# Causal mask of the forgetting attention moved from TensorE to GpSimd, diagonal groups dealt between full ones

### What is the reference?

```python
u = rmsnorm(h, pre_norm_g)
proj = u @ w_in            # latents, q/k/v of the forgetting branch, gates
o_mla = causal_block_attention(q_m, k_m, v_mla, MLA_SCALE)
y_mla = (o_mla * silu(z_mla)) @ w_br_mla
cum = cumsum(log_sigmoid(f_logit + fox_forget_b))
o_fox = causal_block_attention(fq, fk, fv, FOX_SCALE, cum)   # logit[t,s] += cum[t] - cum[s]
y_fox = (o_fox * silu(z_fox)) @ w_br_fox
mixed = (sigmoid(gate_a) * y_mla + sigmoid(gate_b) * y_fox) @ w_out
h = h + rmsnorm(mixed, post_norm_g)
# in the attention: s = where(key_pos <= query_pos, s, -inf); softmax; @ v
```

### What was edited?

For the forgetting pairs alone: the mask matmul is left out and GpSimd sets the exponentials above the diagonal to zero in PT after ScalarE has written them; the plan has a "mask" entry behind the score of the group that follows, and the value matmul waits for the select instead of the exponential. The groups with a diagonal are dealt one by one between the full ones (full, diagonal, full, ...) in place of coming last. The product with the gates goes from GpSimd to VectorE, behind the normalization. The latent pairs keep their form.

```diff
-def score_groups(M):
+def score_groups(mla, M):
...
+    if mla:
+        return groups
+
+    plain, masked = [g for g in groups if not g[-1][3]], [g for g in groups if g[-1][3]]
+    out = []
+    while plain or masked:
+        out += plain[:1] + masked[:1]
+        plain, masked = plain[1:], masked[1:]
+    return out
+
+def selected(G):
+    return not G.mla and G.blocks[-1][3]
...
                     plan.append(("score", G))
+                    if unmasked:
+                        plan.append(("mask", unmasked.pop(0)))
+                    if selected(G):
+                        unmasked.append(G)
                     if len(late) == 3:
                         plan.append(("value", late.pop(0)))
...
-                          start=True, stop=(not diag))
-            if diag:
+                          start=True, stop=(not diag or not G.mla))
+            if diag and G.mla:
                 t = te.matmul(ST[s][:, j, 0:128], lhsT=ident_bf[:, :], rhs=maskneg[:, :], start=False, stop=True)
...
-        qt.wait_ge(exp_done, G.n)
+        if selected(G):
+            qt.wait_ge(pool_done, ("mask", G.n))
+        else:
+            qt.wait_ge(exp_done, G.n)
...
+        if not G.mla:
+            tok = slice(G.M * 512, (G.M + 1) * 512)
+            qv.wait_ge(dve_done, ("norm",) + key)
+            qv.wait_ge(dve_done, sz[G.M])
+            ve.tensor_tensor(out=OGB[orow, G.pair, tok], in0=TMP[orow, :], in1=SZ[orow, tok], op=ALU.mult).then_inc(*dve_done.up(("og",) + key))
...
+    def pool_mask(G):
+
+        P = PT[G.n % 4][:, len(G.blocks) - 1, 0:128]
+        qg.wait_ge(exp_done, G.n)
+        ge.affine_select(out=P, in_=P, pattern=[[1, 128]], compare_op=ALU.is_ge, fill=0.0, base=0, channel_multiplier=-1).then_inc(*pool_done.up(("mask", G.n)))
+
+        qg.wait_ge(pool_done, ("mask", G.n))
```

More of the change, by code:

```diff
@@ L90, in score_groups @@
         i += k
-    return groups
+    if mla:
[8 more added lines that the diff above has]
+    return not G.mla and G.blocks[-1][3]
 K_TOK = {0: [(0, 512), (512, 512), (1024, 128)]}
@@ L209, in attention_plan @@
     late = []
+    unmasked = []
     for at, (mla, pair) in enumerate(heads):
@@ L212, in attention_plan @@
             items = items_of(at, M)
-            groups = score_groups(M)
+            groups = score_groups(mla, M)
             total, work = columns(items), 2 * sum(g[0][1] * len(g) for g in groups)
@@ L230, in attention_plan @@
             place(items, 1 << 30)
+    for G in unmasked:
+        plan.append(("mask", G))
     for G in late:
@@ L682, in tensor_program @@
         tensor_branch(0, freed)
-        qt.wait_ge(pool_done, ("og", False, 7, 1, 3))
+        qt.wait_ge(dve_done, ("og", False, 7, 1, 3))
         tensor_branch(1, freed)
@@ L901, in vector_proj @@
             if (p.i, 1) in sz:
-                qv.wait_ge(pool_done, sz[p.i, 1])
+                qv.wait_ge(*sz[p.i, 1])
             qv.wait_ge(act_done, ("tanh", u))
@@ L934, in vector_norm @@
         if ("tmp", G.head) in sz:
-            qv.wait_ge(pool_done, sz["tmp", G.head])
+            qv.wait_ge(*sz["tmp", G.head])
         ve.transpose(out=RT[drow, :], in_=OP[G.slot_o][drow, :]).then_inc(*dve_done.up(("rt0",) + key))
@@ L943, in vector_norm @@
         ve.tensor_tensor(out=TMP[orow, :], in0=OP[G.slot_o][orow, :], in1=RT[drow, :], op=ALU.mult).then_inc(*dve_done.up(("norm",) + key))
-        sz["tmp", G.head] = sz[G.M, G.head] = ("og",) + key
+        sz["tmp", G.head] = sz[G.M, G.head] = (pool_done if G.mla else dve_done, ("og",) + key)
+        if not G.mla:
[3 more added lines that the diff above has]
+            ve.tensor_tensor(out=OGB[orow, G.pair, tok], in0=TMP[orow, :], in1=SZ[orow, tok], op=ALU.mult).then_inc(*dve_done.up(("og",) + key))
     def vector_attention(sz):
@@ L1117, in pool_attention @@
                     turn = pool_next_weights(it, turn)
+            elif what == "mask":
+                pool_mask(it)
             elif what == "value" and it.last:
@@ L1122, in pool_attention @@
                     turn = None
-                pool_gated(it, sz[it.M])
+                if it.mla:
+                    pool_gated(it, sz[it.M])
     def pool_next_weights(p, turn):
@@ L1141, in pool_next_weights @@
         return turn
+    def pool_mask(G):
[3 more added lines that the diff above has]
+        qg.wait_ge(pool_done, ("mask", G.n))
     def pool_gated(G, z):
-        og = OGA if G.mla else OGB
         rows = slice(0, 64) if G.head == 0 else slice(64, 128)
@@ L1150, in pool_gated @@
         qg.wait_ge(dve_done, z)
-        if G.mla and G.pair == 2:
+        if G.pair == 2:
             qg.wait_ge(tk_saved, "all")
-        ge.tensor_tensor(out=og[rows, G.pair, tok], in0=TMP[rows, :], in1=SZ[rows, tok], op=ALU.mult).then_inc(*pool_done.up(("og",) + key))
+        ge.tensor_tensor(out=OGA[rows, G.pair, tok], in0=TMP[rows, :], in1=SZ[rows, tok], op=ALU.mult).then_inc(*pool_done.up(("og",) + key))
         qg.wait_ge(pool_done, ("og",) + key)
```

### What did one profiled run look like?

The page is one execution under the profiler, slowest core; times in us unless marked ns, Lnnn a source line. Parts: engine busy times, 40 slices in busy tenths (PEclk is TensorE's granted clock), DMA queues, the critical chain, the costliest instruction groups (busy, mean ns, idle before and its releaser), DMA issues.

```text
span 2031.9 us, 35319 instructions; the slowest of 8 cores (2024.9 to 2031.9 us)
## 1 busy us (share of the span) xinstructions
PE 1908.5 (94%) x11787; PEld 977.1 (48%) x11787; DVE 962.8 (47%) x1666; ACT 1344.4 (66%) x1827; POOL 351.6 (17%) x441
## 2 busy tenths in 40 slices
PE   4779899999999999999999999999999999999997
PEld 3544444444444444555555555565555554444443
DVE  7876566565546656443434334343434342212226
ACT  4648688888888888767676767667676768311122
POOL 5841010111101111001010101010110111102434
PEclk9879899999999999999999999999999999999999
DMA  6610000000000000001010101000010101225234
GB/s 189 186 42 10 16 11 1 10 1 10 5 6 10 1 11 2 11 4 22 3 22 3 22 3 22 3 13 11 9 16 4 22 2 22 42 39 97 42 112 199
DMA packets 26735, 63.78 MB, mean 31 GB/s; under 512 B 3584, under 2 KB 8000, under 8 KB 26496
## 3 DMA queue, kind: packets, MB, share of 16 engines
q0 software_dynamic: 14896, 23.43, 7.7%
q1 hardware_dynamic: 11664, 38.09, 5.8%
HBM read 74.65 MB, written 9.19 MB: 41 GB/s over the span
## 4 chain that ended last, share of the span: by engine, by line
PE 83%; ACT 6%; DVE 5%; issue 4%; DMA 2%; POOL 1%; ACTq 0%; DVEq 0%; SPq 0%; POOLq 0%
PE ST L588 24%; PE OP L605 21%; PE PJ L560 6%; PE PJ L555 6%; PE PJ L539 5%; ACT ARENA L748 4%; PE ST L651 3%; PE ST L653 3%; PE PJ L564 3%; ACT FLr L748 1%; PE PJ L653 1%; PE OP L653 1%; PE OP L651 1%; PE PJ L651 1%; PE ST L591 1%
## 5 line engine op out<-in xcount | busy, mean ns | idle before, releaser
L748 ACT ACTIVATE ARENA<-ST 128x1024 bf16<-128x1024 f32 (+3 forms) x1056 | 897.7, 869 | 293.8 <-PE ST L588 188.3
L588 PE MATMUL ST<-ARENA 128*128 128x512 bf16 (+7 forms) x2112 | 572.6, 346 | 21.7 <-ACT FLr L748 7.6
L785 DVE CAST ARENA<-PJ 64x512 bf16<-64x512 f32 (+3 forms) x594 | 326.0, 567 | 440.5 <-PE PJ L555 137.3
L605 PE MATMUL OP<-ARENA 128*128 128x512 bf16 (+3 forms) x1584 | 428.1, 346 | 0.0
L748 ACT ACTIVATE FLr<-ST 128x1024 bf16<-128x1024 f32 (+3 forms) x352 | 305.5, 868 | 96.4 <-PE ST L588 54.1
L588 PEld LDWEIGHTS ST<-ARENA 128*128 128x128 bf16 (+1 forms) x2112 | 181.1, 98 | 251.9 <-issue 129.8
L605 PEld LDWEIGHTS OP<-ARENA 128*128 128x128 bf16 x1584 | 145.0, 97 | 141.7 <-issue 2.2
L1153 POOL TENSOR_TENSOR OGBf<-TMP,ARENA 64x512 bf16<-64x512 f32 x64 | 73.6, 1150 | 673.2 <-DVE TMP L943 673.2
L1153 POOL TENSOR_TENSOR OGAf<-TMP,ARENA 64x512 bf16<-64x512 f32 x64 | 73.6, 1150 | 574.8 <-DVE TMP L943 573.5
L560 PE MATMUL PJ<-WBIG,uT 128*128 128x128 bf16 x2112 | 150.3, 219 | 0.1
L560 PEld LDWEIGHTS PJ<-WBIG,uT 128*128 128x128 bf16 x2112 | 133.3, 97 | 33.8 <-issue 1.8
(11 more groups left out here) (205 smaller groups left out, 2002.5 us busy)
## 6 DMA issues: line engine op xcount, KB each, us to landing
OGAf<-xl SPq DMA_DIRECT2D x24, 512.0 KB, 4.9
WBIG<-w_grp POOLq DMA_DIRECT2D x48, 256.0 KB, 3.6
out<-ARENA SPq DMA_DIRECT2D x16, 512.0 KB, 2.7
uT<-xl SPq DMA_DIRECT2D x13, 512.0 KB, 11.1
ARENA<-xl SPq DMA_DIRECT2D x12, 512.0 KB, 4.9
WBIG<-w_bra POOLq DMA_DIRECT2D x8, 256.0 KB, 4.2
TKreg<-w_brf POOLq DMA_DIRECT2D x8, 256.0 KB, 4.2
TKreg<-w_grp POOLq DMA_DIRECT2D x8, 256.0 KB, 4.9
```

Source lines behind the costliest of these rows:

```text
L588: t = te.matmul(ST[s][:, j, 0:n], lhsT=key_block(G, blk)[0:rows, :], rhs=QX[G.head][0:rows, G.M * 512 + off:(G.M + 1) * 512], start=True, ...
L605: t = te.matmul(OP[G.slot_o][:, off:512], lhsT=value_block(G, blk), rhs=PT[G.n % 4][:, j, 0:n], start=(G.first and j == 0), stop=(G.last a ...
L748: ae.activation(out=PT[it.n % 4][:, 0:ng, 0:it.width], in_=ST[it.n % 2][:, 0:ng, 0:it.width], func=AF.Exp, scale=float(MLA_SCALE if it.mla ...
L785: ve.tensor_copy(out=out, in_=in_).then_inc(*dve_done.up(*event))
```

### How fast was the old version?

| | before |
|---|---|
| time, median of 3 runs | 2103.74 us (2031.31 to 2280.82) |
| the profiled execution, its own time | 2032.94 us |
| its span, slowest core | 2031.9 us |
| PE / ACT / DVE / POOL busy over the span | 94% / 66% / 47% / 17% |
| 1300 to 1500 us: PE / ACT / DVE / POOL busy | 197.99 / 140.56 / 84.80 / 22.86 us |
| 1500 to 1700 us: PE / ACT / DVE / POOL busy | 198.33 / 139.14 / 81.39 / 18.33 us |
| granted TensorE clock, 1300 to 1700 us | 1.00 |
| mask matmuls, both branches | 512, recorded 219 ns each |
| normalizing product on VectorE, 64x512 | 688 ns each |

### Did it help?

Run time stayed within half a per cent, down by 0.35%.

The median time after is 2025.51 us (2024.19 to 2163.75), before 2150.68 us (2031.31 to 2297.64); both hold executions in which one die ran at a lower granted clock, and all that follows rests on executions without it. There the ratio is 0.9965, 95% interval 0.9954 to 0.9976: some 7 us are gained, of 20 forecast.

What follows compares the result with a forecast made beforehand. The prediction took TensorE to set the time in the forgetting pairs. From 2032.9 us it took 13 for mask matmuls and 7 for the dealing, with nothing added for select or product: 2013 us, range 1990 to 2090.

Steps and rivals of the forecast that it cites:

- full groups between narrow ones remove half of the waits at the ends of heads: Ends of 64 heads, forgetting pairs: about 0.24 us wait each, 15 us at most; dealing counted on for half, 7 us.
- every mask matmul taken out shortens the run by its 0.05 us: Diagonal groups of the forgetting pairs: 256 mask matmuls removed from TensorE, about 0.05 us each, 13 us saved.
- the select hides: Between exponential and value matmul: a 0.29 us GpSimd select and two hand-overs fit in 1.7 us, adding nothing.
- The way to the other side that was named: GpSimd's queue: selects behind weight issues and projection waits delay 256 value groups 0.3 us each, adding 77; slower over 2%: 0.08.
- the product on VectorE is free: Behind the normalization: 64 products of about 0.69 us, 44 us on half-idle VectorE, delay only projection copies with a second buffer.
- the sign that TensorE sets the time: Forgetting pairs, 1300 to 1700 us: TensorE's records cover 396 of 400 us, so matmul columns taken out shorten the run.

### Why was the prediction wrong in size?

**The outcome and its main cause.** The kernel became 0.35% faster, about 7 us, where 20 us were forecast (13 from the mask matmuls, 7 from the dealing, nothing for the rest). TensorE's columns fell by 13.7 us in the forgetting stage, as computed, but its waits there rose from 24.6 to 31.8 us in place of falling by 7. Nearly all of them, 29.3 us, are of score matmuls for exponentials, and 23.1 us of these stand where no projection matmul fills TensorE's time between two scores of one buffer. There the chain from a score over its exponential to the next score in the same buffer sets the pace, and both steps of the forecast misread it.

**The step that failed: full groups between narrow ones remove half of the waits at the ends of heads, 7 us, and make none.** With the dealing alone the stage took 866.2 to 866.4 us on the eight cores against 863.7 to 864.0, 2.4 us more, and waits before scores rose from 24.0 to 26.7 us. The wait that the forecast rested on, 0.24 us of a score for an exponential at the start of the next head, was real, but such waits stood at 39 of the 64 heads and were 9.5 us in all, not 15. The dealing cut them to 5.4 us, 4.1 less in place of 7; the largest, before tile 1, stayed, as tile 0 has one full group and keeps its order. It also cut the waits before diagonal groups inside a head, from 10.4 to 0.3 us. But those before full groups, for which the forecast had put nothing, rose from 4.2 to 21.1 us. A wait arises wherever TensorE has less to do than the chain takes. An exponential of a full group took 1.02 us, and from the end of its scores' columns to the next score in its buffer most such waits ended 1.48 or 1.54 us later. At the end of tile 1 TensorE had for this time two value matmuls of a narrower group, two score matmuls of 128 columns and two value matmuls of 512, 0.85 us in all. Dealt, a narrow group between full ones leaves TensorE as short of work as before, in other places. Spreading the projections further cut waits before scores from 29.3 to 22.8 us, which bears this out, though the stage gained only 1.2 us by it, as projections then waited 3.9 us for their bank and the granted clock fell to 0.50 for 3.4 us on seven cores.

**The step that was mis-sized: every mask matmul taken out shortens the run by its 0.05 us, 13 us.** With dealing and product in place, taking the masks out shortened the stage from 866.2 to 856.9 us: 9.3 us of 13.7 us of columns. Where a score waits for an exponential and a mask matmul stood in that chain, the wait grew by the mask matmul's own length: 554 to 609, 340 to 393 and 107 to 162 ns. At one such place the distance between the two scores was 1.92 us with the mask matmul and 1.92 us without. Waits with no mask matmul in their chain didn't grow (558 ns in both, and 238 ns in both). Waits before scores make up 2.7 us of the loss, the length of some 50 of the 256 mask matmuls; another 1.8 us are one wait of a value matmul for a select in the first pair. In the old order, with the product on VectorE in both kernels, taking the masks out gave less still, 6.4 us (868.5 to 862.1).

**What was right: the select hides.** With 0.29 us of length and 1.7 us of room, value matmuls waited 2.0 us in the whole stage. The way to the other side that was named, selects stuck behind other work in GpSimd's queue, happened once in the changed kernel, in the first pair, where the last product of the latent pairs is still in that queue (timeline after):

```profile
883.30 1.15 POOL L1191 TENSOR_TENSOR OGAf<-TMP,ARENA 64x512 bf16<-64x512 f32 x1 [2.97 <-DVE TMP L966]
...
884.65 0.29 POOL L1178 TENSOR_SCALAR_AFFINE_SELECT ARENA<-ARENA 128x128 bf16<-128x128 bf16 x1 [0.20 <-ACT ARENA L771]
...
885.09 0.48 PE L628 MATMUL OP<-ARENA 128*128 128x384 bf16 x2 [1.62 <-POOL ARENA L1178]
```

GpSimd stood 2.97 us until the normalization was done, multiplied, and only then ran the select; the value matmul came 1.8 us late. With the product left on GpSimd for the forgetting pairs too, this happened throughout: selects stood behind a product that waited for the normalization, value matmuls waited some 76 us, and the kernel was 3.2% slower than before.

**What was right only in company: the product on VectorE is free.** The forecast said that it delays only copies that have a second buffer. Moved alone, it lengthened the stage by 4.6 us, as projection matmuls then waited for their bank (0.67 us once in seven of the pairs). In the dealt order that wait is gone (866.2 us with the product, 866.4 without, masks on TensorE in both). This is what the dealing gave: with select and product but the old order the stage took 862.1 us, 5.2 more than in the changed kernel. So the dealing was worth something, but it paid off a debt of the product's move, and not by shortening waits for exponentials, which are 27.6 us before scores in the old order and 29.3 in the changed kernel.

**The stage was not bound as it looked.** The forecast took 396 busy us of 400 as the sign that TensorE sets the time and that every column taken out counts. The records cover 854.9 of 863.9 us of the stage, while the starts show 24.6 us of waits. The Trainium skill, Perfetto Trace Analysis, section Identifying the Most-Contended Engine, warns that TensorE's matmul busy share is not a good measure of how close a kernel is to its roofline. The trace agrees with the warning, with 854.9 us of records against 822.4 us of columns; the page's reason, that pipelined instructions look smaller, is not what shows here, where the records are longer than the columns.

**Open.** Of the 7.2 us by which waits grew, the runs put 2.7 on the dealing, 2.7 on mask time returned before scores and 1.8 on value matmuls. That the last product of the latent pairs holds up the select of the first pair is read from the trace; no run moved it away. Why the product's wait goes away in the dealt order is not shown beyond the times.

### What carries over to other kernels?

Before counting the columns that a change takes from TensorE, add up its waits from start to start, tile by tile: work removed inside the chain that a wait closes returned here as wait, and reordering moved waits to places where nothing filled them. Changes that only look independent should be priced together: here one move alone cost 4.6 us, nothing beside another, and leaving it out of the whole change cost 73 us, 12.9 of them by TensorE's lower clock next to its waits. An engine that hands a step to a waiting consumer must have nothing in its queue that itself waits for a later one.

### What did the runs show of the hardware?

A GpSimd select of 128x128 took 282 to 305 ns in 248 of 256 cases, but 845 to 847 ns in the six where it started with VectorE's product, and 449 and 458 in two more that met its later part. From the timeline of the changed kernel:

```profile
1101.00 0.69 DVE L966 TENSOR_TENSOR TMP<-OP,RT 64x512 f32<-64x512 f32 x1
...
1101.32 0.29 POOL L1178 TENSOR_SCALAR_AFFINE_SELECT FLr<-FLr 128x128 bf16<-128x128 bf16 x1 [1.44 <-ACT FLr L771]
...
1101.80 0.85 POOL L1178 TENSOR_SCALAR_AFFINE_SELECT ARENA<-ARENA 128x128 bf16<-128x128 bf16 x1 [0.19 <-POOL FLr L1178]
1101.80 0.69 DVE L972 TENSOR_TENSOR OGBf<-TMP,ARENA 64x512 bf16<-64x512 f32 x1
```

The first select ran beside another VectorE product, which reads PSUM and SBUF, and kept its 0.29 us; the second met one that reads two SBUF tiles and ended about 0.16 us after it. So, at the select's usual pace, some half of it was still to do when the product was over (an estimate from 0.16 of 0.29 us). The Trainium skill, GPSIMD Engine Reference, section Key points, says that GpSimd shares its SBUF interfaces with VectorE and contends with instructions of VectorE that have two SBUF inputs; the trace agrees, at 555 ns for one meeting. Six such meetings and two shorter ones are 3.6 us of GpSimd's time, within the room that the selects have.
